# A three-slot ring of weights with six buffers of rounded pieces, rounded two pieces further ahead

**Profiler page.** The page is one execution under the profiler, slowest core; times in us unless marked ns, Lnnn a source line. Parts: engine busy times, 40 slices in busy tenths (PEclk is TensorE's granted clock), DMA queues, the critical chain, the costliest instruction groups (busy, mean ns, idle before and its releaser), DMA issues.

```text
span 2578.5 us, 39413 instructions
## 1 busy us (share of the span) xinstructions
PE 2436.4 (94%) x16664; PEld 2148.9 (83%) x16664; DVE 1457.6 (57%) x2496; ACT 1145.4 (44%) x2155; POOL 78.2 (3%) x56
## 2 busy tenths in 40 slices
PE   8997999999999997999998997999999999998999
PEld 8986888889999995989996755687787689998999
DVE  7766554465665565556646997533333533246665
ACT  6553222346565564546544253432232333345554
POOL 0012222000000000000000000000000000000000
PEclk9998999999999997999999998999999999999999
DMA  6322544535354541334442200222322232124443
GB/s 249 143 98 95 181 176 179 196 131 180 115 188 163 195 175 69 129 133 156 168 158 78 96 17 22 76 82 74 114 78 77 84 145 82 67 99 162 164 171 141
DMA packets 49312, 329.40 MB, mean 128 GB/s; under 512 B 5360, under 2 KB 6512, under 8 KB 15344
## 3 DMA queue, kind: packets, MB, share of 16 engines
q1 hardware_dynamic: 46944, 320.19, 34.5%
q10 hardware_dynamic: 2192, 6.69, 0.7%
HBM read 325.80 MB, written 1.05 MB: 127 GB/s over the span
## 4 chain that ended last, share of the span: by engine, by line
PE 85%; DVE 10%; ACT 3%; issue 1%; DMA 0%; SPq 0%; ACTq 0%; DVEq 0%
PE psum L367 66%; DVE conv L2340 3%; PE psum L1514 2%; PE psum L935 2%; PE psum L1165 2%; PE psum L1154 2%; PE psum L1162 2%; PE psum L2459 1%; PE psum L1505 1%; DVE piece_lo L355 1%; DVE rstd L1669 1%; ACT piece_hi L333 1%; PE psum L941 1%; PE psum L1761 1%; PE psum L2447 1%
## 5 line engine op out<-in xcount | busy, mean ns | idle before, releaser
L355 DVE TENSOR_TENSOR piece_lo<-ring,piece_hi 128x512 fp32r<-128x512 f32 (+1 forms) x1100 | 713.2, 652 | 793.3 <-ACT piece_hi L333 779.6
L333 ACT ACTIVATE piece_hi<-ring 128x512 fp32r<-128x512 f32 (+1 forms) x1100 | 654.6, 599 | 933.7 <-PE psum L367 923.9
L367 PE MATMUL psum<-modulated_hi,piece_hi 128*128 128x512 f32 (+1 forms) x1152 | 398.7, 346 | 16.0 <-DVE modulated_lo L1715 8.9
L367 PE MATMUL psum<-x_hi,piece_hi 128*128 128x256 f32 x1392 | 396.1, 285 | 7.5 <-DVE piece_lo L355 3.6
L367 PE MATMUL psum<-modulated_lo,piece_hi 128*128 128x512 f32 (+1 forms) x1152 | 394.4, 342 | 0.0
L367 PE MATMUL psum<-modulated_hi,piece_lo 128*128 128x512 f32 (+1 forms) x1152 | 394.1, 342 | 0.0
L367 PE MATMUL psum<-x_lo,piece_hi 128*128 128x256 f32 x1392 | 393.1, 282 | 0.0
L367 PE MATMUL psum<-x_hi,piece_lo 128*128 128x256 f32 x1392 | 392.8, 282 | 0.0
L367 PEld LDWEIGHTS psum<-x_hi,piece_hi 128*128 128x128 f32 x1392 | 265.8, 191 | 11.9 <-issue 5.5
L367 PEld LDWEIGHTS psum<-x_lo,piece_hi 128*128 128x128 f32 x1392 | 265.7, 191 | 0.7 <-issue 0.5
L367 PEld LDWEIGHTS psum<-x_hi,piece_lo 128*128 128x128 f32 x1392 | 265.7, 191 | 0.0
(11 more groups left out here) (399 smaller groups left out, 3822.9 us busy)
## 6 DMA issues: line engine op xcount, KB each, us to landing
ring<-in_w_ada SPq DMA_DIRECT2D x48, 1024.0 KB, 4.8
ring<-in_w SPq DMA_DIRECT2D x44, 1024.0 KB, 4.8
ring<-in_gu SPq DMA_DIRECT2D x44, 1024.0 KB, 4.8
ring<-in_w_ret SPq DMA_DIRECT2D x24, 1024.0 KB, 4.8
ring<-in_w_in SPq DMA_DIRECT2D x23, 1024.0 KB, 4.8
ring<-in_w SPq DMA_DIRECT2D x32, 704.0 KB, 4.0
ring<-in_down SPq DMA_DIRECT2D x32, 704.0 KB, 4.1
ring<-in_w_kv SPq DMA_DIRECT2D x16, 1024.0 KB, 4.8
```

What stands on the lines that cost most here:

```text
L333: act.activation(k.piece_hi[p % PIECES][:, 0:hi - lo], k.ring[s % RING][:, lo:hi], ACT.Copy).then_inc(*m.up("piece_hi"))
L355: dve.tensor_tensor(k.piece_lo[p % PIECES][:, 0:hi - lo], k.ring[s % RING][:, lo:hi], k.piece_hi[p % PIECES][:, 0:hi - lo].bitcast(F32), A ...
L367: ins = pe.matmul(out, l, r, start=start and q == 0, stop=stop and q == 2)
```

**Timings so far.**

| what | value |
|---|---|
| median of 3 runs | 2582.54 us (2581.53 to 2582.72) |
| profiled execution | 2580.07 us, span 2578.5 us |
| TensorE busy | 2436.4 us (94%) |
| VectorE busy | 1457.6 us (57%) |
| ScalarE busy | 1145.4 us (44%) |
| DMA queue of the weights | 320.19 MB, 34.5% of 16 engines |
| granted TensorE clock, mean | 0.975 |

**Computes.**

```python
def swiglu_ffn(h, w_gu, w_down):
    a, b = jnp.split(h @ w_gu, 2, axis=-1)
    return (jax.nn.silu(a) * b) @ w_down

def reference(x, mem, ...):
    x = first_block(x, mem, ...)     # SSD and RWKV mixers, attention over mem, causal attention, SwiGLU
    return second_block(x, ...)      # adaLN, conv module and retention mixer, SwiGLU
```

**Patch.** The ring has three slots instead of four, and there are six buffers of hi and of lo pieces instead of four. A new function `led` lets ScalarE and VectorE, wherever they are given pieces up to some number, go on by two more, also into the next slab where that is the next in the ring's order. A wait of VectorE on its own earlier operations is added in the RWKV finish.

```diff
-RING = 4
+RING = 3
 PARTS = 4
 PIECE = 4 * P
-PIECES = 4
+PIECES = 6
+LEAD = PIECES - PARTS
...
+def led(k, upto):
+
+    last = upto // PARTS
+    while last + 1 < len(k.rounded) and PARTS * last + PARTS <= upto + LEAD and k.rounded[last + 1] == k.rounded[last] + 1:
+        last += 1
+    return min(upto + LEAD, PARTS * last + PARTS - 1)
+
+
 def act_piece(k, upto):
 
     act, m = k.act, k.m
-    while k.hi_at < min(upto + 1, PARTS * len(k.rounded)):
+    while k.hi_at <= led(k, upto):
...
 def dve_piece(k, upto):
 
     dve, m = k.dve, k.m
-    while k.lo_at < min(upto + 1, PARTS * len(k.rounded)):
+    while k.lo_at <= led(k, upto):
...
         take(1)
+        dve.wait_ge(*m.prev("rwkv_dve"))
         dve.wait_ge(*k.m.at("rwkv.g"))
```

**Estimate beforehand.** TensorE was taken to set the pace where the change acts. Gains of 2.6, 1 to 2 and 3 us, less under 0.1, were summed to 6 to 7 us, giving 2576.3 us, range 2571 to 2581.5.

**Outcome.** About level: a run takes 0.28% less time than it did.

The changed kernel takes 2575.86 us (median of 11 runs, 2570.38 to 2584.17) against 2582.72 us for the kernel before in the same runs. The ratio is 0.9972, with a 95% interval of 0.9961 to 0.9984: faster by 6.9 us between the medians, or 0.28% by the ratio (0.16% to 0.39%, 4 to 10 us). The profiled execution took 2570.38 us (span 2568.9 us). That is the fastest of the eleven and 5.5 us under their median, so differences of the two traces are read stage by stage here, and not as a whole.

The account below looks back on a forecast made before the run.

Parts of the forecast that it names:

- The waits on used buffers stay what they were: ScalarE and VectorE, whole kernel: lead and buffers both grow by two, so a lo piece's 652 ns is moved, not added.
- the linear stages run without a gap: Long linear stages: TensorE sets the pace, 22 slabs in 125.01 us, 5.68 us a slab, so the lead buys nothing.
- TensorE's waits for a lo piece: What the change can remove: 13.4 us in all, 7.6 us of it in the finish of the RWKV stage.
- The gate's matmuls come 2.6 us earlier in the RWKV finish: RWKV finish: slabs 1 and 2 run unbroken to about 524.6 instead of 527.18, bringing the gate's matmuls 2.6 us forward.
- slabs 3 and 4 add 1 to 2 us: RWKV finish: waits for slabs 3 and 4 should add 1 to 2 us of gain, though VectorE's own chain limits that.
- Half of the other waits for lo pieces, 3 us: Outside the RWKV finish: five waits of 5.8 us, the longest 2.9, about half counted as gain, 3 us.
- Three slots are enough: Ring: a 1 MB slab lands 4.8 us after issue, and a freed slot has about two slab times, 11.4 us.
- bursts of adaLN slabs that three slots don't cover: Ring, adaLN slabs: 0.3 us lost on each of 48 would end at about 2591 us; chance of slower 0.06.
- The pace of those slabs: Ring: the adaLN slabs are drawn about every 5.2 us, which leaves two periods.
- The cost of VectorE's added wait: VectorE: its added wait costs under 0.1 us.

**Why the prediction came out right in size, and what it had not seen.**

The change gave two more buffers and, with the lead, spent both at once. Forecast were 2576.3 us and a gain of 6 to 7 us; measured were 2575.86 us and 6.9 us. But the buffers by themselves are worth much more than the whole change. Six buffers with the old places in the orders took 2555.5 us, 28.2 us faster than before. The lead put on top of that costs 20.4 us. **The main cause of the small outcome is that the lead leaves no free buffer**: most of the six buffers' gain is handed back, and what stays is mainly what the change brings in the RWKV finish, where TensorE followed VectorE piece by piece. So the time came out right, while the forecast had no sight of the 28 us that the buffers are worth.

**The waits on used buffers stay what they were: right, and the costliest sentence of the prediction.** ScalarE waited 925.7 us for a used buffer with four buffers and three slots, 907.8 in the changed kernel, and 454.7 with six buffers and no lead. I took those waits for harmless, since TensorE is busy 94% of the time and the linear stages run without a gap. They are harmless inside a stage. At its end the release comes with the last matmul, and a hi piece and a lo piece stand in the orders ahead of the work that the next stage waits for: at the end of one `down` stage of the changed kernel VectorE's last elementwise work began 1.27 us behind the release, and without the lead it began at once. The kernel before had the same at its stage ends. The largest such place is in the retention stage, where TensorE waited 4.6 or 4.7 us for elementwise work behind a lo piece in all four kernels without a free buffer, and not in the four with one. A late start also cost clock: the 528 matmuls behind the `down` stage took 124.75 us at a granted clock that began at 0.78, and 123.45 us without the lead, at 1.00. Of the chain of work that ended last, 39.9 us were rounding in the kernel before, 35.7 in the changed kernel, and 15.3 with six buffers and no lead. The 24.6 us between the first and the last compare with 23.9 us between the spans of the two profiles (2578.5 and 2554.6), of which 20.2 us are TensorE's idle time. The match is not exact accounting: between the changed kernel and the one without a lead it is 20.4 us of rounding against 14.3 us of span. I had asked only for what the change removes from TensorE's waits for a lo piece, 13.4 us, and not what the rounding held up behind it.

That it is the spare buffer, and not the place of the pieces in the orders, was shown by two kernels that keep one: six buffers and a lead of one took 2550.8 us, five buffers and no lead 2554.3. TensorE was idle for 138.6 to 143.0 us in the four kernels that leave no buffer free, and for 121.9 to 124.8 in the four that leave one or two. The Trainium skill, page "Perfetto Trace Analysis", section "Identifying Performance Opportunities", says that a gap that keeps coming back on the engine that should be saturated can mean too few buffers for the next tile. These runs agree: a fifth buffer was worth 29 us (2583.5 - 2554.3), though the gaps showed up as waits for elementwise results and not for buffers.

**The gate's matmuls come 2.6 us earlier in the RWKV finish, and slabs 3 and 4 add 1 to 2 us: right, but not all of it by the lead.** The gate's matmuls came 3.15 us earlier relative to the stretch's first slab, 20.99 us instead of 24.14, and slabs 1 and 2 ran as one block. With the lead switched off there alone it was 24.13 us again. The block of 96 matmuls that takes up the stage's result came 4.51 us earlier, 36.09 us instead of 40.60, so 1.36 us were added on the way. Those come from the buffers, as that block started 15.1 us behind the gate's matmuls with the lead and with the lead off in the finish, and 16.5 us behind them in the kernel before. The profile shows only 3.1 us where the next long block starts (73.43 us from the first slab instead of 76.53), since the 96 matmuls ran at a granted clock of 0.88 instead of 1.00 and took 13.14 us instead of 11.74. With three slots alone, where the orders are those of before, they took 13.24, so such a loss occurs without the change too.

**Half of the other waits for lo pieces, 3 us: mis-sized.** Outside the finish TensorE had waited five times for a lo piece, 5.8 us in all. The largest, 2.9 us, is the start of the program, where the first piece has nothing ahead of it to be rounded behind; it measured 3.0 after. One of 1.4 us, behind a `w2` stage, stayed 1.4. Gone are the three small ones, 1.6 us together. At the first slabs of the retention stage 1.2 us went with one of them, as TensorE no longer had to wait behind a copy of VectorE's.

**Three slots are enough: right.** With three slots, four buffers and no lead the kernel took 2583.24 us, ratio 0.9998 (0.9987 to 1.0008). The forecast risk, bursts of adaLN slabs that three slots don't cover, did not show: in that kernel ScalarE waited for the ring once, 3.6 us at the start, and in the changed kernel 3.9 us in all. The pace of those slabs had been misread, without effect: TensorE took up the 48 of them every 5.7 us on average in the trace of before, at steps of 2.9 to 8.1 us, and not every 5.2.

The terms were 2.6 us, 1 to 2 us and 3 us, less 0.1, which makes 6.5 to 7.5 us and not the 6 to 7 that the forecast put down. In the traces they are about 4.5 us in the finish, read ahead of the clock's loss, and some 2 us elsewhere, against 6.9 measured with an interval of 4 to 10. That the numbers meet so closely is partly luck. The traces of the kernel before and of the changed one differ by 9.6 us, of which only 3.5 are TensorE's idle time (142.1 and 138.6), and some of the rest is its clock. Between 978 and 1035 us of the kernel before and 975 and 1030 us of the changed one, the same attention work ran at a granted clock of 0.66 and 0.73. From the start of the block of matmuls ahead of it to the start of the one behind, it took 116.25 and 113.59 us. Both clocks are means over stretches at 2.4 GHz and stretches at 1.2 GHz, in work where TensorE runs short groups of matmuls and idles between them. With three slots alone, where the orders are those of before, it took 114.47. So that stretch moves by nearly 2 us between traces with no change in the orders, and I don't count it as the change's. The cost of VectorE's added wait, forecast at under 0.1 us, was not measured by itself.

**What to carry to other kernels.**

When an engine prepares operands ahead through a set of buffers, count the buffers less how far ahead its order takes it. If nothing is left, each preparation is tied to a release by the consumer, and whatever stands behind it in the order, such as the elementwise work on the last result, is tied too. In this kernel that cost 20 to 29 us of 2580. So add a buffer before adding a lead, and keep at least one free. Read it from the chain of waits: preparation that sits between the consumer's last operation of a stage and the stage's elementwise work is lost time, even where the consumer never waits for an operand.

**What the runs showed that I had not expected.**

One kernel without any difference between its runs spreads over 12 us: with three slots alone, eleven runs took 2577.27 to 2589.39 us, at granted clocks of 0.978 and 0.972 for those two. Single traces differ by as much as 1.8 us in the attention stretch near 1000 us alone, with the same orders (116.25 us in the kernel before, 114.47 with three slots alone). TensorE works there in short groups between waits. Near its start, the same six matmuls took 1.51 us in the kernel before and 0.85 us in the changed kernel:

```profile
994.11 1.51 PE psum L1989 x6
```

```profile
990.69 0.85 PE psum L1999 x6
```

Differences of a few us between two single profiles of this kernel are therefore to be read beside the granted clock of the stretch.
